# The low parts of the key and value weights on VectorE instead of GpSimd

**Trace summary.** One profiled execution on the slowest core, in us unless ns is written; L12 is line 12 of the kernel. 1 busy time (PEld: TensorE's weight loads), 2 busy tenths in 40 slices (PEclk: granted clock), 3 DMA queues, 4 the chain that ended last, 5 costly groups with the idle time before them and its releaser, 6 DMA issues.

```text
span 486.5 us, 6292 instructions; the slowest of 8 cores (482.3 to 486.5 us)
## 1 busy us (share of the span) xinstructions
PE 442.1 (91%) x2131; PEld 305.3 (63%) x2131; DVE 264.7 (54%) x577; ACT 242.8 (50%) x431; POOL 247.6 (51%) x227
## 2 busy tenths in 40 slices
PE   3999999999998799798988999999999999998983
PEld 3687867868755578587867888344545555544542
DVE  0676898572458135575588321311243654756884
ACT  4636788953742743643343526042256445344752
POOL 1365877733524245375666814100158777837632
PEclk9999999999999999799998999999999999998998
DMA  7977241210234223312134212699999989898900
GB/s 216 325 227 270 77 129 44 89 41 2 88 121 139 86 88 116 143 45 88 49 94 162 88 43 71 214 299 330 343 323 297 318 257 287 286 287 280 318 0 25
DMA packets 23767, 81.54 MB, mean 168 GB/s; under 512 B 3118, under 2 KB 4006, under 8 KB 23608
## 3 DMA queue, kind: packets, MB, share of 16 engines
q1 hardware_dynamic: 22722, 78.38, 49.4%
q0 software_dynamic: 800, 2.74, 1.5%
q10 hardware_dynamic: 214, 0.03, 0.0%
HBM read 78.34 MB, written 2.80 MB: 167 GB/s over the span
## 4 chain that ended last, share of the span: by engine, by line
PE 67%; DVE 17%; ACT 8%; issue 6%; DMA 2%; ACTq 0%; DVEq 0%
PE pg L769 49%; PE pm L769 14%; ACT t_tmp L1651 2%; DVE t_uv L1262 2%; DVE t_WL L1171 2%; DVE t_more_WL L1171 2%; ACT L1651 2%; ACT t_WH L1651 1%; PE pm L992 1%; DVE t_uv L1255 1%; DVE t_ug L1255 1%; DMA t_kvT<-in_x_dram 1%; ACT t_more_WH L1651 1%; DVE t_tmp L1502 1%; DMA t_raw<-in_weights_dram 1%
## 5 line engine op out<-in xcount | busy, mean ns | idle before, releaser
L2041 POOL TENSOR_TENSOR t_WL<-t_raw,t_WH 128x512 fp32r<-128x512 f32 (+1 forms) x56 | 98.9, 1777 | 111.3 <-ACT t_WH L1651 111.0
L769 PEld LDWEIGHTS pm<-t_tmp 128*128 128x128 f32 x344 | 48.8, 194 | 16.7 <-issue 7.3
L769 PE MATMUL pm<-t_tmp 128*128 128x128 f32 x344 | 53.4, 281 | 4.6 <-ACT t_tmp L1651 4.6
L1651 ACT ACTIVATE t_tmp<-pm 128x512 f32<-128x512 f32 (+1 forms) x52 | 27.5, 530 | 49.3 <-PE pm L992 29.3
L1651 ACT ACTIVATE t_WH<-t_raw 128x512 fp32r<-128x512 f32 (+2 forms) x59 | 46.3, 806 | 11.2 <-PE pg L769 7.9
L769 PE MATMUL pg<-t_XH,t_WH 128*128 128x512 f32 (+1 forms) x120 | 50.4, 420 | 0.9 <-DVE t_XL L1164 0.8
L769 PE MATMUL pg<-t_XL,t_WH 128*128 128x512 f32 (+1 forms) x120 | 46.9, 390 | 0.0
L2147 POOL TENSOR_TENSOR t_tmp<-t_tmp,t_lev 128x256 f32<-128x256 f32 x40 | 30.3, 766 | 27.4 <-PE pm L992 12.7
L769 PE MATMUL pg<-t_XH,t_WL 128*128 128x512 f32 x112 | 43.8, 391 | 0.0
L1651 ACT ACT_TABLE_LOAD x27 | 34.6, 1283 | 1.7 <-PEq L2299 1.3
L1512 DVE SCALAR_TENSOR_TENSOR t_tmp<-pm,t_tmp 128x256 f32<-128x256 f32 x32 | 13.6, 424 | 39.8 <-PE pm L769 38.9
(11 more groups left out here) (355 smaller groups left out, 1016.7 us busy)
## 6 DMA issues: line engine op xcount, KB each, us to landing
t_raw<-in_weights_dram SPq DMA_DIRECT2D x76, 512.0 KB, 5.1
t_more_raw<-in_weights_dram SPq DMA_DIRECT2D x30, 512.0 KB, 6.7
t_last_raw<-in_weights_dram SPq DMA_DIRECT2D x28, 512.0 KB, 6.7
t_kvT<-in_x_dram SPq DMA_DIRECT2D x4, 512.0 KB, 7.4
t_tmp<-in_mem_prompt_dram SPq DMA_DIRECT2D x1, 1024.0 KB, 12.2
t_memT<-in_mem_cols_dram SPq DMA_DIRECT2D x1, 1024.0 KB, 15.0
t_Kn<-in_cache_mem_k_dram SPq DMA_DIRECT2D x1, 1024.0 KB, 7.4
t_Vn<-in_cache_mem_v_dram SPq DMA_DIRECT2D x1, 1024.0 KB, 8.1
```

The source lines that it names most:

```text
L769: return pe.matmul(out, lhsT, rhs, start=start, stop=stop)
L1651: return act.activation(out, in_, fn, **kw)
L2041: q = pool.tensor_tensor(low_of(n)[:, m], buffer(n)[:, m], high_of(n)[:, m].bitcast(F32), ALU.subtract)
```

**Starting point.**

| what | us |
|---|---|
| median of 3 runs (489.99 to 490.89) | 490.03 |
| the profiled execution's own time | 488.55 |
| its span on the slowest core (cores 482.3 to 486.5) | 486.5 |
| TensorE matmul busy | 442.1 (91%) |
| VectorE busy | 264.7 (54%) |
| ScalarE busy | 242.8 (50%) |
| GpSimd busy | 247.6 (51%) |

**Computes.**

```python
x = x + mixing_block(rmsnorm(x, norm_mix), ...)
# in mixing_block:
proj = h @ w_in
a_qkv, a_z, a_b, a_a, b_x, b_gate, c_q, c_f, c_i, c_g = jnp.split(proj, splits, axis=-1)
qkv, a_conv_new = causal_dwconv(a_qkv, a_conv_prev, a_conv_w)
qkv = jax.nn.silu(qkv)
q, k, v = [t.reshape(bsz, length, H_A, -1) for t in jnp.split(qkv, 3, axis=-1)]
...
o_a, a_s_new = gated_delta_rule(q, k, v.astype(f32), g, beta, a_s.astype(f32))
```

**Patch.** The list of slots whose low parts VectorE makes gets the eight slots of the keys and values, 3 to 10, besides those of the last stage. The subtraction is the same on both engines, and its place in the schedule stays.

```diff
 _down = FIRST_SLOT[G_OF[("down", 0)]]
-LOW_BY_DVE = [n for n in SPLIT if n >= _down + HL + MORE_HL - 1 and n % 3 and n - _down not in (6, 7)]
+LOW_BY_DVE = [n for n in SPLIT if OUTS[SLOTS[n][0]][0] in ("k", "v")]
+LOW_BY_DVE += [n for n in SPLIT if n >= _down + HL + MORE_HL - 1 and n % 3 and n - _down not in (6, 7)]
```

**Outcome.** Run time stayed within half a per cent, up by 0.34%.

The kernel became slower: 491.21 us (median of 7 runs, 491.04 to 492.50) against 489.76 us for the kernel before on the same footing (7 runs, 488.45 to 490.89). The ratio is 1.0034, with a 95% interval of 1.0019 to 1.0050, so 0.9 to 2.4 us.

The account below looks back on a forecast made before the run. The prediction took TensorE to bound the kernel between 21 and 97 us, where the change acts. With VectorE's balance about zero, 490.0 - 0.3 = 489.7 us, range 488.5 to 491.3.

Parts of the forecast that it names:

- TensorE bounds the stretch, and at most 0.3 us can be won: Between 21 and 97 us TensorE's matmuls run almost gapless; at most its 0.3 us wait for key squares goes.
- The low parts of the values come later, but three buffers cover that: Slot 10's low part comes at about 77 us, against 70.5 before; its matmuls begin near 80.8 us.
- VectorE takes on 3.7 us but loses its stalls beside GpSimd; the balance is about zero: VectorE, 54 to 81 us: three low parts add 3.7 us; lost stalls save 1.8 and about 2 us.
- GpSimd's products for the recurrence start earlier: Relieved GpSimd makes them sooner, so VectorE's two squarings before are less disturbed, about 2 us won.
- TensorE sees at most the 0.3 us: With VectorE's balance about zero, TensorE gains at most its 0.3 us wait for the squares of the keys.
- the full stretch of VectorE: The time from 54 to 81 us in which VectorE has no idle time.
- The strongest way to a slower end: VectorE's low parts from 54 to 81 us take 2.3 to 3.4 us, slot 10 up to 2 us late; 492 us.

Follow-up runs that it names:

- the two variants in which TensorE waits for nothing there: Against the changed kernel: slots 3 to 5 back on GpSimd, 489.21 us; GpSimd's recurrence products held until the gates' decay is made, 490.23 us.

**Why the prediction was wrong.**

I forecast as good as no change, 489.7 us against 490.0 us, and the kernel took 491.21 us. The main cause is a wait of 1.2 us of TensorE, on every core, for the decay of the gates, which VectorE makes near 47 us. It was absent before, when the decay was ready 1.85 us ahead of TensorE; the change made it 3.13 us late. Of that, 1.65 us are low parts of slots 3 to 5 in VectorE's queue, and 1.48 us are two tiny operations that stood still beside products of GpSimd, which started ten microseconds earlier. Neither alone exceeds the slack. With the whole change but those products held back until the decay was made, the wait vanished and the kernel took 490.23 us, 1.0008 of the kernel before (0.9993 to 1.0023). With slots 3 to 5 left on GpSimd it took 489.21 us (0.9991, 0.9973 to 1.0010), with only them moved 492.2 us (1.0053, 1.0036 to 1.0071).

Point by point:

- "TensorE bounds the stretch, and at most 0.3 us can be won": right in kind. The wait of 0.3 us for the squares of the keys went. It was worth 0.5 us of the stage (about 16 to 97 us), to judge by the two variants in which TensorE waits for nothing there (medians 79.13 against 79.66 us).
- "The low parts of the values come later, but three buffers cover that": right. The last one was ready at 77.7 us where I had put about 77, and no weights were waited for.
- "VectorE takes on 3.7 us but loses its stalls beside GpSimd; the balance is about zero": right for 54 to 81 us. A product fell from 2.47 to 0.68 us, two squarings with their products from 5.9 to 2.8 us.
- "GpSimd's products for the recurrence start earlier": right, and this is where the forecast broke. I counted what they stop disturbing near 55 us, and did not ask what they would disturb near 44 us.
- "TensorE sees at most the 0.3 us": this step failed. I looked for harm only in the full stretch of VectorE, and only in weights that come too late. VectorE also hands TensorE the gates, in a stretch where it has idle time and TensorE no waits, and the slack of that handing over (1.85 us) was never measured. Three low parts of 1.22 us in front of it would have been reason enough to measure it, although they turned out to delay the decay by only 1.65 us. That tiny operations stand still beside GpSimd could also have been read before: in the kernel before, two products on 2 and 16 columns took 2.28 and 1.13 us beside instructions of GpSimd.
- The strongest way to a slower end was named as late weights of slot 10. The time that it gave, 492 us, is near the measured one, and 491.21 us lies just inside my range (up to 491.3), but both are luck: the mechanism was another. Moving the low parts of slots 6 to 10 alone cost nothing that could be measured, and in the change none of them took more than 1.22 us. Only with GpSimd's products held back did the one of slot 10 take 3.27 us, and 0.5 us were lost behind it, by the trace's waits through ScalarE and not through late weights.

The sum of the stage is settled: 1.5 us lost to the new wait, 0.5 us won with the old one, 0.9 us in all (before rounding: 1.47 - 0.53 = 0.94), the same on eight cores. The measured 1.45 us lie 0.5 us above that, within an interval of 0.9 to 2.4 us. Where this rest lies, if it is there, stays open; in the profiled execution the cores were 0.9 us behind, and no more, until 147 us after the start of the stage. A loss of clock behind the wait, such as the variant with slots 3 to 5 alone on VectorE showed on five cores, is a possible source, but in the profiled execution of the changed kernel the granted clock was 1.00 on all cores from 44 to 60 us.

**What to carry to other kernels.**

When work moves from one engine to another, list everything that the receiving engine hands to the bottleneck behind the new work, with the slack of each; the large transfers may have room and a chain of 0.2 us operations none. Then follow the engine that was relieved: what it starts earlier may meet other work there. Here, holding that back by one wait took the loss off again, but no more: 1.5 us won in the stage, 0.5 us given back behind it. A stage measured from one event to another on each core shows half a microsecond that the total hides, if its end lies behind everything that the variant moved.

**What the runs showed of the hardware.**

- An operation of VectorE on 2 columns took 0.81 to 2.24 us in place of 0.16 to 0.17 us when GpSimd was in a product or subtraction of its own, and ended as that did; it hit a `TENSOR_TENSOR` (1.05 and 1.22 us), a `TENSOR_SCALAR` (1.12 and 2.24 us) and a `SCALAR_TENSOR_TENSOR` (0.81 us), but not a `RECIPROCAL` (0.16 us while GpSimd's product was under way). The length of the stop is what is left of GpSimd's instruction, not that of the operation.
- It works both ways: a product of GpSimd that started beside a subtraction of VectorE took 2.06 us in place of 1.28 us.
- A wait cost TensorE more than the trace lists: 1.2 us of idle time lengthened the stage by 1.5 us, 0.3 us by 0.5 us, 0.3 to 0.4 us by 0.65 us.
- With slots 3 to 5 alone on VectorE, TensorE's waits of 1.4 to 1.5 us were followed on five of eight cores by a mean granted clock of 0.66 to 0.89 between 47 and 55 us, at a further 1.2 to 1.6 us each; three cores with the same waits kept 1.00. In the profiled execution of the change, waits of 1.2 us left it at 1.00 on all eight.
